# Encoder block on eight cores: order of the first loads, normalized x kept in place, projections by chunk over two groups

### What does this kernel compute?

```python
mod = silu(c) @ w_ada + b_ada                      # 6 vectors of 1024; shift_m, scale_m come first
h = rms_norm(x, g_norm_mix) * (1 + scale_m) + shift_m
q_a, kv_a, k_rope, conv_in, gate_logits = split(h @ w_in)
q = rms_norm(q_a) @ w_q_up ; k_nope, v = split(rms_norm(kv_a) @ w_kv_up)
y_a = softmax(q k^T * scale) v @ w_attn_o          # 8 heads, with rotary parts from positions
u, u_gate = split(conv_in)
z = u * sigmoid(u_gate)
z = silu(layer_norm(depthwise_conv(z, w_dw, b_dw)))  # width 31
y_b = z @ w_conv_out
x = x + gate_m * ((sigmoid(g_a) * y_a + sigmoid(g_b) * y_b) @ w_out)
h2 = rms_norm(x) * (1 + scale_f) + shift_f
x = x + gate_f * ((silu(h2 @ w_ffn_gate) * (h2 @ w_ffn_up)) @ w_ffn_down)
return rms_norm(x)
```

### What does the change do?

The list of operations is reordered. VectorE multiplies x by the reciprocal root straight into `hT`, as an operation of its own (`xn`) that needs no modulation and comes before it, and the gain and shift are then applied in place; the ring `xh` serves the convolution alone. The products of groups 0 and 1 alternate chunk by chunk. On the queues, the positions come behind four chunks of x. The projection weights wait until chunk 5 of group 1 has landed (`xl13`), the last of them (`win0`) until chunk 5 of group 2 has. Group 2 of x waits for `win4`, group 3 for `wv`, and the convolution weights and the query weights for chunk 5 of group 3. On ScalarE both sines move behind the squares of group 0. At the end of the front stage two query heads are made earlier, and the reciprocal root of the LayerNorm comes behind the second exponential of attention. Two tiles get views with the same storage (`wrs`), and the norm of group 3 gets a tile of its own.

```diff
         xs(0, (c,))
         xm(0, (c,))
     xr(0)
+    do("xn", 0, range(8))
     t.use(("mods", 0), turn["n"] % 8)
     turn["n"] += 1
     F.append(("mods0",))
     do("h", 0, range(8))
     xs(1, range(8))
-    out(("cu", 0, 0))
     xm(1, range(8))
     xr(1)
+    do("xn", 1, range(8))
     do("h", 1, range(8))
-    out(("ug", 0, 0))
-    t.ends("t", t.ring("t", ("ug", 0, 0), NT), t.free(("cu", 0, 0)))
-    do("glu", 0, (0,))
-    pairs(0, (1,))
-    pairs(1, (0,))
-    xs(2, range(4))
-    pairs(1, (1,))
-    xm(2, range(4))
-    xs(2, range(4, 8))
-    pairs(0, (2,))
+    for c in range(4):
+        pairs(0, (c,))
+        if c == 3:
+            xm(2, range(4))
+            xs(2, range(4, 8))
+        pairs(1, (c,))
+        if c == 2:
+            xs(2, range(4))
     xm(2, range(4, 8))
     xr(2)
-    do("h", 2, range(4))
-    pairs(0, (3,))
-    xs(3, range(4))
-    do("h", 2, range(4, 8))
-    pairs(1, (2,))
-    xm(3, range(4))
-    xs(3, range(4, 8))
-    pairs(1, (3,))
-    xm(3, range(4, 8))
-    xr(3)
+    do("xn", 2, range(8))
     for a in (0, 2):
         b = a + 1
         kva(a)
-        if a == 0:
-            do("h", 3, range(4))
         kva(b)
         rmsk(a)
         kr(a)
         rmsk(b)
         if a == 0:
-            do("h", 3, range(4, 8))
+            do("h", 2, range(8))
         kr(b)
-        qa(a, 0)
+        if a == 0:
+            xs(3, range(4))
+        out(("qa", a, 0))
+        if a == 0:
+            xm(3, range(4))
+        square(("qa", a, 0))
         qa(a, 1)
         small("kn", a, (0,))
         qst(a)
         small("kn", a, (1,))
         if a == 0:
+            xs(3, range(4, 8))
             pairs(2, (0,))
+            xm(3, range(4, 8))
+            xr(3)
             small("kn", 0, (2, 3))
             small("v", 0, (0, 1))
-            pairs(3, (0,))
-            do("dg", 0, (0, 1))
+            do("xn", 3, range(4))
             small("v", 0, (2, 3))
+            do("xn", 3, range(4, 8))
             qa(1, 0)
             qa(1, 1)
             pairs(2, (1,), lambda: qst(1))
-            do("dg", 0, (2, 3))
-            small("kn", 1, (0,))
-            pairs(3, (1,))
-            do("dg", 0, (4, 5))
-            small("kn", 1, (1,))
-            n = 6
-            for i, (g, c) in enumerate(((2, 2), (2, 3), (3, 2), (3, 3))):
+            do("h", 3, range(8))
+            do("dg", 0, (0, 1))
+            small("kn", 1, (0, 1))
+            n = 2
+            for i, (g, c) in enumerate(((3, 0), (3, 1), (2, 2), (2, 3), (3, 2), (3, 3))):
                 pairs(g, (c,))
                 do("dg", 0, range(n, n + 2))
                 n += 2
-                if i < 2:
-                    small("kn", 1, (2 + i,))
-                else:
-                    small("v", 1, (2 * i - 4, 2 * i - 3))
+                if i == 1:
+                    small("kn", 1, (2, 3))
+                elif i > 2:
+                    small("v", 1, {3: (0,), 4: (1,), 5: (2, 3)}[i])
         else:
             qa(3, 0)
...
@@ -304,9 +298,8 @@
             small("v", 3, (k - 5,), 6 + k % 2)
         if k == 2:
             do("dg", 0, (14, 15))
-        if k == 15:
-            out(("qh", 0, 0), 6)
-            out(("qh", 0, 1), 7)
+        if k in (10, 11):
+            out(("qh", 0, k - 10), k - 4)
     cst(t, 14)
     cst(t, 15)
...
@@ -643,10 +637,11 @@
                     e.wait_ge(s[event[0]], event[1])
 
             e.dma_start(out=vecs, in_=vecs_d).then_inc(s["vecs"], 16)
-            e.dma_start(out=ropi[64:128, 0, :], in_=bass.AP(pos_h, 0, [[0, 64], [1, 1024]])).then_inc(s["pos"], 16)
-            e.dma_start(out=pos2[64:128, :], in_=bass.AP(pos_h, 1024, [[0, 64], [1, 1024]])).then_inc(s["pos"], 16)
             for c in range(8):
                 e.dma_start(out=xs[0][:, c, :], in_=x_d[c, :, gcol(0)]).then_inc(s["xl%d" % c], 16)
+                if c == 3:
+                    e.dma_start(out=ropi[64:128, 0, :], in_=bass.AP(pos_h, 0, [[0, 64], [1, 1024]])).then_inc(s["pos"], 16)
+                    e.dma_start(out=pos2[64:128, :], in_=bass.AP(pos_h, 1024, [[0, 64], [1, 1024]])).then_inc(s["pos"], 16)
             e.wait_ge(s["md2"], 16)
             for c in range(8):
...
@@ -658,6 +653,10 @@
                 e.dma_start(out=kT[64:96, 1:NH, gcol(g)], in_=bass.AP(KV, 64 * KVW + g * GT, [[KVW, 32], [0, NH - 1], [1, GT]])).then_inc(s["krd"], 16)
 
             for g in (2, 3):
+                if g == 2:
+                    e.wait_ge(s["win4"], 16)
+                else:
+                    e.wait_ge(s["wv"], 16)
                 for c in range(8):
                     e.wait_ge(s["xh"], 8 * (g - 2) + c + 1)
...
@@ -699,13 +698,17 @@
 
             for i in range(4):
                 e.dma_start(out=kTm[:, 4 * i:4 * i + 4, :, :], in_=wada_d[4 * i:4 * i + 4].rearrange("j p k m -> p j k m")).then_inc(s["md%d" % i], 16)
+            e.wait_ge(s["xl13"], 16)
             for i in (1, 5, 2, 6, 3, 7, 4, 8, 0):
+                if i == 0:
+                    e.wait_ge(s["xl5"], 32)
                 e.dma_start(out=win9[:, i, :, :], in_=win_d[i]).then_inc(s["win%d" % i], 16)
             e.dma_start(out=wkr, in_=wkr_d).then_inc(s["wkr"], 16)
             e.dma_start(out=wkn, in_=wkn_d).then_inc(s["wkn"], 16)
             e.dma_start(out=wv, in_=wv_d).then_inc(s["wv"], 16)
             for i in range(2):
                 load(("qa", 0, i), wqa_d[i])
+            e.wait_ge(s["xl13"], 32)
             e.dma_start(out=wcv, in_=wcv_d).then_inc(s["wcv"], 16)
             e.dma_start(out=wq, in_=wq_d).then_inc(s["wq"], 16)
...
@@ -1016,13 +1018,14 @@
                     square(label, xs[g % 2][:, c, :])
                 elif kind == "xr":
                     if g == 0:
+                        sine(0)
                         sine(1)
                         e.wait_ge(s["consts"], 7)
-                    rstd(("xst", g), rsx[g], (None, None, ("xh", 8), ("xh", 24))[g])
+                    rstd(("xst", g), rsx[g], (None, None, ("xh", 8), None)[g])
                 elif kind == "h" and g == 1:
                     c = label[2]
                     e.wait_ge(s["xh"], 8 + c + 1)
-                    e.activation(out=hT[:, c, gcol(1)], in_=xh[(8 + c) % NXH], func=AF.Identity, scale=gsT[:, c:c + 1],
+                    e.activation(out=hT[:, c, gcol(1)], in_=hT[:, c, gcol(1)], func=AF.Identity, scale=gsT[:, c:c + 1],
                                  bias=modT[:, c:c + 1]).then_inc(s["hw"], 1)
                 elif kind == "ug":
...
@@ -1045,22 +1048,15 @@
                     need(T.full(label))
                     square(label, bank(T.bank[label][0]))
                 elif kind == "rq":
-                    rstd(("qst", g), rs[0], T.free(("qa", g - 1, 1)) if g else ("xh", 32), 4.0)
+                    rstd(("qst", g), rs[0], T.free(("qa", g - 1, 1)) if g else ("xh", 24), 4.0)
                 elif kind == "cv":
                     k = g
                     need(T.full(label))
                     square(label, bank(T.bank[label][0]), bias=vecs[:, V_BDW + k:V_BDW + k + 1])
                     if k >= NXH:
                         need(T.tile[("sq", ("cv", k + NSQ - NXH))][1] if k + NSQ - NXH < 16 else ("cst", 16 - NXH))
-                    elif k == 0:
-                        e.wait_ge(s["hw"], 32)
                     e.activation(out=xh[(32 + k) % NXH], in_=bank(T.bank[label][0]), func=AF.Identity,
                                  bias=vecs[:, V_BDW + k:V_BDW + k + 1]).then_inc(s["xh"], 1)
-            need(T.free(("cq",)))
-            e.activation(out=crs, in_=crs, func=AF.Ln).then_inc(s["cvr"], 1)
-            e.wait_ge(s["cvr"], 1)
-            e.activation(out=crs, in_=crs, func=AF.Exp, scale=-0.5).then_inc(s["cvr"], 1)
-
             for label in T.order:
                 kind, g = label[0], label[1]
@@ -1069,6 +1065,11 @@
                     if N >= NPT:
                         e.wait_ge(s["pv"], N - NPT + 1)
                     e.activation(out=pT[N % NPT], in_=PSB[N % 2][:, :], func=AF.Exp, scale=ATTN_SCALE).then_inc(s["exp"], 1)
+                    if N == 1:
+                        need(T.free(("cq",)))
+                        e.activation(out=crs, in_=crs, func=AF.Ln).then_inc(s["cvr"], 1)
+                        e.wait_ge(s["cvr"], 1)
+                        e.activation(out=crs, in_=crs, func=AF.Exp, scale=-0.5).then_inc(s["cvr"], 1)
                 elif kind == "zt":
                     e.wait_ge(s["zm"], 2 * g + 2)
...
@@ -1188,19 +1186,19 @@
             for label in T.front:
                 kind = label[0]
                 g = label[1] if len(label) > 1 else 0
-                if kind == "h":
+                if kind == "xn":
                     c = label[2]
-                    n = 8 * g + c
-                    i = n % NXH
                     if c == 0:
                         need(T.at[("xr", g)])
-                    if n >= NXH:
-                        e.wait_ge(s["hw"], n - NXH + 1)
```

(29 more changed lines are left out.)

### What did one profiled run look like?

How to read it: one execution, slowest core, us unless ns; L and a number is a source line. 1 busy time by engine, 2 the same in 40 slices (tenths; PEclk the granted TensorE clock), 3 DMA queues, 4 the chain that set the end, 5 groups by cost and what they waited for, 6 DMA issues and landing times.

```text
span 1215.7 us, 17378 instructions; the slowest of 8 cores (1206.2 to 1215.7 us)
## 1 busy us (share of the span) xinstructions
PE 1111.1 (91%) x5205; PEld 481.4 (40%) x5308; DVE 585.6 (48%) x726; ACT 543.7 (45%) x711; POOL 170.0 (14%) x320
## 2 busy tenths in 40 slices
PE   1378999799999999999989999999999989999995
PEld 0133444233433333444434444444444434444442
DVE  6228774589665675434544334212734444433114
ACT  2266475789999999322641111113222731111111
POOL 4022410000101000211111111111111111111100
PEclk9999999899999999999999999999999989999998
DMA  9992130001233126754526555455993445555514
GB/s 169 182 221 53 32 64 9 9 18 27 45 70 70 36 52 174 121 79 75 74 36 88 81 74 73 71 74 95 202 215 54 70 70 76 80 71 73 78 25 138
DMA packets 68165, 100.98 MB, mean 83 GB/s; under 512 B 20848, under 2 KB 26480, under 8 KB 68080
## 3 DMA queue, kind: packets, MB, share of 16 engines
q0 software_dynamic: 39872, 68.99, 37.8%
q1 hardware_dynamic: 28208, 30.88, 9.8%
HBM read 153.21 MB, written 8.39 MB: 133 GB/s over the span
## 4 chain that ended last, share of the span: by engine, by line
PE 82%; ACT 5%; DMA 5%; DVE 4%; issue 3%; SPq 0%; DVEq 0%; POOL 0%; ACTq 0%; POOLq 0%
PE psb L960 23%; PE psb L760 19%; PE psb L972 12%; PE psb L888 9%; PE psb L906 7%; PE psb L823 4%; DMA KV<-w_ada_c 3%; PE psb L867 3%; DMA U<-x_t 2%; ACT U L1071 2%; PE psb L917 1%; ACT xha L1071 1%; PE psb L793 1%; DVE U L1343 1%; ACT U L1083 1%
## 5 line engine op out<-in xcount | busy, mean ns | idle before, releaser
L1071 ACT ACTIVATE U<-psb 128x1024 bf16<-128x1024 f32 x171 | 169.5, 1021 | 11.1 <-PE psb L888 10.3
L888 PE MATMUL psb<-U,KV 128*128 128x512 bf16 x500 | 151.0, 382 | 15.8 <-ACT U L1071 9.8
L960 PE MATMUL psb<-U,KV 128*128 128x512 bf16 x659 | 148.8, 382 | 6.3 <-ACT U L1083 5.5
L1309 DVE RECIPROCAL tt<-psb 64x512 f32<-64x512 f32 x32 | 107.4, 3355 | 73.9 <-PE psb L906 73.7
L1001 ACT ACTIVATE tt<-psb 128x512 f32<-128x512 f32 x93 | 55.3, 597 | 194.3 <-PE psb L960 116.2
L960 PE MATMUL psb<-U,wr 128*128 128x512 bf16 x503 | 115.8, 385 | 6.2 <-ACT U L1083 5.5
L1330 DVE SCALAR_TENSOR_TENSOR U<-psb,small,U 128x512 f32<-128x512 f32 x64 | 48.0, 750 | 150.4 <-PE psb L972 123.9
L906 PE MATMUL psb<-U,KV 128*128 128x512 bf16 x333 | 101.1, 383 | 0.9 <-ACT U L1071 0.4
L960 PEld LDWEIGHTS psb<-U,KV 128*128 128x128 bf16 x672 | 66.0, 98 | 87.6 <-issue 10.2
L1071 ACT ACTIVATE xha<-psb 128x1024 bf16<-128x1024 f32 x85 | 86.8, 1021 | 4.7 <-PE psb L888 4.2
L1092 ACT ACTIVATE U<-U 128x512 bf16<-128x512 f32 x32 | 20.1, 629 | 135.1 <-DVE U L1330 135.1
(11 more groups left out here) (170 smaller groups left out, 1419.9 us busy)
## 6 DMA issues: line engine op xcount, KB each, us to landing
KV<-w_gu_c POOLq DMA_DIRECT2D x42, 256.0 KB, 4.6
U<-x_t SPq DMA_DIRECT2D x32, 256.0 KB, 19.4
wr<-w_ada_c POOLq DMA_DIRECT2D x32, 256.0 KB, 5.3
U<-x_t SPq DMA_DIRECT2D x16, 512.0 KB, 13.4
wr<-w_gu_c POOLq DMA_DIRECT2D x32, 256.0 KB, 4.4
out<-U SPq DMA_DIRECT2D x32, 256.0 KB, 4.4
KV<-w_ada_c POOLq DMA_DIRECT2D x4, 1024.0 KB, 29.7
KV<-w_gate_c POOLq DMA_DIRECT2D x16, 256.0 KB, 5.4
```

Source lines behind the costliest of these rows:

```text
L888: m = e.matmul(bank(2 * (N % 2) + i), kT[:, hd, kt * 128:(kt + 1) * 128], qT[:, hd, :], start=True, stop=True)
L960: m = e.matmul(bank(b), w[:, k, :], m2T[:, k, hcol(g)], start=(k == 0), stop=(k == 7))
L1071: e.activation(out=pT[N % NPT], in_=PSB[N % 2][:, :], func=AF.Exp, scale=ATTN_SCALE).then_inc(s["exp"], 1)
L1309: e.reciprocal(out=rec[o, :], in_=b[dn, lo:lo + 512]).then_inc(s["rc"], 1)
```

### How fast was the old version?

| | |
|---|---|
| median of 3 runs | 1217.2 us (1216.57 to 1219.54) |
| the profiled execution, its own time | 1217.13 us |
| its span, slowest core | 1215.7 us |
| spans of the eight cores | 1206.2 to 1215.7 us |
| TensorE busy | 1111.1 us (91%) |
| VectorE, ScalarE busy | 585.6 us, 543.7 us |
| the four loads of adaLN weights (`w_ada_c`) | 1024 KB each as they land, twice that as read |
| a chunk of x (`x_t`), one of 8 in each of 4 groups | 256 KB |
| a chunk of projection weights (`w_in_c`), one of 9 | 256 KB as it lands, twice that as read |

### What happened to the run time?

Change in run time: -0.66%.

| | before | after |
|---|---|---|
| median time | 1217.2 us | 1209.58 us |
| ratio after/before, 95% interval | | 0.9934 (0.9923 to 0.9946) |
| profiled execution: time, span | 1217.13, 1215.7 us | 1208.06, 1206.5 us |
| spans of the eight cores | 1206.2 to 1215.7 us | 1203.7 to 1206.5 us |

The kernel is 0.66% faster, 8.0 us by the ratio.

A forecast was written before the change was run, and what follows sets the result against it. The prediction took the first loads, not TensorE, to set the pace in the first 213 us. From 1217 us it took 9 for the start and 3 for the front stage's end, added 1 for stalls: 1206 us, range 1198 to 1215.

The forecast's parts named there:

- the second group would be in at about 54 us and ready near 63.5 us: Start: x's second column group, 2 MB at about 0.24 MB per us, lands near 54 us, ready near 63.5 us.
- 9 from the second group's readiness and 16 products more done by then: Start: 69.4 - 63.5 us plus 3.5 us for 16 more products (24 against 8) gives 9 us gained.
- new stalls would cost 1 us: Allowance of 1 us added to the forecast time for new stalls, raising 1205 to 1206 us.
- The strongest way to the other side: Late positions delay the first norm; late x groups and shuffles stall TensorE near 85 to 110 us: about 1223 us; slower 0.07.
- the end of the front stage would give 3 us: Before attention: earlier query heads and two 1 us exponentials not waiting for the LayerNorm root gain perhaps 3 us.
- After that nothing is changed: Behind the front stage's end and the first exponentials: no further change, so no term in the sum.
- the sum: Whole kernel: 1217 - 9 - 3 gives 1205, plus 1 for new stalls: 1206 us.

### Why was the prediction right on the whole and wrong in its parts?

The forecast was 1206 us with 1198 to 1215 us; 1209.6 us were measured. The direction holds; the gain was forecast at 11 us and is 8.0 us.

**The main cause.** The gain has two sources. At the end of the front stage, ScalarE no longer makes the LayerNorm root before the first exponential of attention, and the exponential comes 3.3 us sooner after the start of the convolution. Put alone into the old kernel, this part gave 6.1 us (ratio 0.9950). At the start, the gates, waits in front of loads that are not urgent, let the second column group of x land first. With the new start alone the kernel was 4.6 us faster (ratio 0.9962). Without the gates the new kernel took 1222.8 us (one execution) instead of 1207.6 us: the gates bring the key-value projection about 13 us forward (from 98.5 us in the mean of cores 0 to 3 to 85.8 and 84.4 us in the mean of all cores in two profiles), and the new order of operations then takes 11.5 us more up to the convolution on the slowest core, 1.7 us of it for products that were moved there. The two parts give 10.7 us one by one and 8.0 us together; the intervals allow a plain sum, but about 2 us in attention came with either part alone and only once with both.

**That the second group would be in at about 54 us and ready near 63.5 us: right.** The last square began at 52.2 us, the group was ready at 61.7 us, and the key-value projection started 13.3 us earlier than before. Less 1.7 us for eight products of group 3's sum that now come later, that is 11.6 us of real lead; the prediction had 9 from the second group's readiness and 16 products more done by then. The first weight, held back, set TensorE's start at 56.6 us after a wait of 3.0 us, and it cost nothing of this lead: by 61.7 us 24 products were done, as forecast. The Trainium skill, "DMA: Bandwidth & Descriptors", section "Queues, rings and completion order", says that each engine alternates between the queues that have work for it. The trace agrees in that the two queues slow each other: beside the weights the group's last chunk was squared at 68.2 us (65.0 us in the new kernel without gates), ahead of them at 52.2 us.

**That new stalls would cost 1 us: this step failed.** Between the key-value projection and the convolution the new kernel loses 9.8 us of the 11.6 us, and starts the convolution only 1.8 us earlier. The strongest way to the other side named this stretch, 85 to 110 us, but blamed late positions and late loads. The later positions cost nothing: the first group was ready at 52.8 us, before its first weight. Nor was it the loads: with all gates removed the stretch takes as long, 80.9 to 82.1 us on cores 0 to 3 against 80.4 to 82.7 us with them, where the old order takes 69.1 to 70.8 us. It was the order of the list. Group 3's squares are summed in two halves with a GLU product between them, so its reciprocal root comes late. ScalarE loads its tables twice around that GLU product (1.28 us each), and a key product waits 3.4 us on TensorE for the bank of the sum; the granted clock falls to 0.50 in that hole, and the query products behind it take 5.2 instead of 3.6 us. With the norm of group 3 in one piece and all loads as they were, this hole was gone (TensorE waited 1.8 us for a GLU product instead), the kernel took 1204.0 us against 1207.6 us, and the last core began the convolution at 164.8 us instead of 169.8 us (168.2 us in a second profile). A second hole of 3.0 us waits for group 3 of h, whose gain and shift stand on VectorE behind the query norm of group 1 and a GLU product. It was still there, 4.0 us long, with the root early; no run moved it, so what it costs is not shown. The Trainium skill, "ScalarE: Activation LUTs", section "What ACT_TABLE_LOAD costs", gives 1283 ns for such a load, and the trace agrees with 1.28 us. A drain of about the same length that it adds is not to be seen here: the load began 0.02 us behind the pass before it, and the first pass 0.02 us behind the load.

**That the end of the front stage would give 3 us: the wait was sized right, the clock was left out.** Convolution to first exponential fell from 46.1 to 42.8 us, 3.3 us. With the root moved alone it is 43.1 us, so the earlier query heads gave only 0.3 us of this wait. What was missing is the 2.8 us gained in attention: before, TensorE stood still from 215.0 to 218.9 us and was granted 0.50 up to 222 us and beyond; after, it kept 1.00 on seven of the eight cores. How much of the 2.8 us the hole explains is open. With the old end behind the new start the wait is as long, yet the clock of 200 to 260 us was 0.94 to 0.97 instead of 0.91, and attention took 270.7 us in the mean of the cores; in a second profile of the new kernel, with no hole, it took 270.9 us.

**"After that nothing is changed": right.** From the end of attention on, the two profiles differ by 1.3 us on the slowest core and by 0.4 us in the mean of the eight cores. No run separates that from chance.

So the sum came out near partly by luck: its errors ran against each other. On the profile's slowest core, where 11 us were forecast: 8.8 us less by stalls, 2.6 us more by lead at the start, 0.3 us and 2.8 us more at the end of the front stage, and 1.3 us behind attention, 9.2 us in all. The 4.6 us timed for the new start alone are more than the 2.2 us by which its last core began the convolution earlier, since that kernel also had a better clock behind the front stage: first exponential to end of attention took 270.2 us on core 0 instead of 272.7 us.

### What carries over to other kernels?

An earlier start is worth only what survives the next place where engines wait for each other. Follow a landmark per stage through both traces, and price the order of the operations as well as the loads. When two queues share the DMA engines, a gate in front of the less urgent one can bring the urgent load in earlier, here by 13 us, while TensorE waited 3.0 us for the first held-back weight. An operation whose inputs are ready is still late if it stands in the list behind one whose inputs are not: with its root early, group 3 of h got its gain and shift only 20 us behind the root. A wait of TensorE can cost more than its length, as the 3.4 us here with the clock at half behind it: look at the granted clock there, in more than one profile, before pricing its removal.

### What did the runs show of the hardware that was not expected?

The same hole at the end of the front stage (46.1 us from convolution to first exponential on every core) left a mean clock from 200 to 260 us of 0.91 on all eight cores in one profile and 0.94 to 0.97 in another, and attention took 272.6 to 272.8 us in the first, 270.2 to 271.7 us in the second; a part of the 0.91 is a second dip, between 240 and 260 us. The cores differ in when they begin the convolution: 163.2 to 171.6 us before, 166.3 to 169.8 us after. In the mean of the cores the new start is only 0.8 us earlier there in these two profiles, but a second profile of the same new kernel began 2.1 us earlier still (163.6 to 168.2 us), so one profile does not measure this gain. Nor is contention between the loads shown as what spreads the cores: without the gates cores 0 to 5 began within 3.5 us of each other (178.4 to 181.9 us).
